# Choosing head 0's experts alone at the start of each layer's retrieval, head 1's one quarter chunk later

## The chip, the cores and the metric

One core of one Trainium2 chip runs the whole program, so every time is that of this one core. The metric is the device time of one execution in microseconds (us), lower is better. Engines are named as in the profile: PE (TensorE), DVE (VectorE), ACT (ScalarE), POOL (GpSimd, which here issues the gathers) and SP (SyncE, which issues the weight loads).

## The reference

Two trunk layers run over 256 latent tokens and, in the first layer, 256 context tokens, all with 1,024 features in f32. Each layer has a mixer (attention, in layer 0 with pooling beside it) and then a PEER channel mixer, which fetches single-neuron experts from tables of 16,384 rows. The change touches the PEER part only:

```python
q = (xc @ w_q).reshape(PEER_CHUNK, PEER_HEADS, PEER_DKEY)          # 8 heads of 256
s1 = einsum('chd,nd->chn', q[..., :128], keys1)                    # 128 scores each
s2 = einsum('chd,nd->chn', q[..., 128:], keys2)
v1, i1 = top_k(s1, 16); v2, i2 = top_k(s2, 16)
sv, si = top_k(v1[:, None] + v2[None, :], 16)                      # 16 experts of 256 pairs
idx = i1[si // 16] * 128 + i2[si % 16];  g = softmax(sv)
a = gelu(einsum('chkd,cd->chk', u_tab[idx], xc))
out = einsum('chk,chkd->cd', g * a, v_tab[idx])
```

Per token and head 16 rows of `u_tab` and 16 of `v_tab` are fetched, 4 KB each.

## The kernel before, in words

Tokens are worked in tiles of 128 (tiles 0 and 1 are latent, 2 and 3 context). Layer 0 retrieves for tiles 2, 3, 0, 1 in this order, layer 1 for 0 and 1. One head of one tile is a **chunk**: 16 gathers of u rows and 16 of v rows, each of 128 rows x 4 KB = 0.52 MB, issued by POOL (L609). A chunk is cut in four **quarter steps** of four experts. Layer 0 has 128 steps, layer 1 has 64.

Everything that one layer needs beside the gathers is written out by hand in one list, `SCHEDULE` (L242). Every engine walks this same list in its order and executes only the items that concern it, so the list fixes each engine's order and an engine that waits holds everything behind it. A layer is: a front (`front0`, `front1`: the mixer up to the transposed, normed tokens HT), then `first_choice` (L116), then `gather_stages` (L101), which lays the quarter steps out and puts the items of `fills0` and `fills1` behind the step whose number they carry.

The items around the change:

- `("score", l, tiles, heads)` for a pair of heads and both tiles. PE makes the products Q of head a with 32 recorded matmuls (L1365), then Q of head b, then R of each (L1373, scores against the two key tables). R of a head needs ACT's copy of its Q into QS (L1109); ACT copies R into SC (L1115). The w_q weights of a pair are two blocks of 1 MB, brought by SP (L582) into the three slots of WR in turn. The next block for a slot is issued when the last Q of the pair that used it is made.
- `("xin", l, tile)`: eight transposes (L1151) that put the tile's tokens in PSUM for the dot products.
- `("topk", l, tile, q, part)` for pair q on DVE. Part 0 finds the 16 best of 128 in four lists (two heads, two sides: L679, L682, L686) and marks the scores as used. Part 1 forms 50 candidates per head (L930) and picks 16. Then ACT takes exp (L1119). Part 2 turns positions into expert numbers with three passes over 128 x 1600 (L943, L946, L948), expands them (L714), **waits for ACT's exp**, and writes IDX and the weights WG (L957), which signals `chosen`. ACT's exp stands in ACT's order at part 2.
- `("ixT", ...)` and `("ixD", ...)`: PE and DVE transpose the chosen numbers into IDV for the v gathers.
- `("experts", l, tile, h, q)`: DVE makes four dot products (L693), 1.22 us each; POOL issues four u gathers of this chunk and four v gathers of the chunk before; PE adds four v rows of the chunk before (L1165).
- `("weights", ...)` behind the last step of a chunk: gelu on ACT (L1124), the product on DVE (L978), PE's spread (L1397).

u and v have a ring of 8 places each. With gathers and dot products both counted from 0, POOL may issue u gather n only when dot product n - 8 is made, and v gather n likewise when row n - 8 is summed on PE. At the start of chunk c it also waits for `chosen` of the pair that holds the head:

```python
if q == 0:
    pool.wait_ge(chosen.sem, chosen.at("topk", l, tile, h // 2))
    if c > 32 * l:
        turned(l, c - 1)
```

In the list before, `first_choice` is score (0, 1), xin, the three parts of pair 0's choice, two small items (layer 0), score (2, 3). Then fills at step 0: ixT of pair 0, score (4, 5), part 0 of pair 1; step 1: ixD, part 1; step 2: bc (layer 0), part 2; step 3: ixT of pair 1 and, in layer 0, two normA (L789); step 4: score (6, 7), ixD, and in layer 0 two normB (L803). The first chunk has no v gathers beside it. Below, u16 is the first u gather of chunk 1 and v12 the 13th v gather of chunk 0, issued in step 7.

Of the kernel before, what the change touches and what calls it, by code (L numbers as in the profile page):

```python
# [35 lines left out]
EARLY_ROWS = (3, 5, 7, 10, 12, 14)  # L36
EPS = 1e-6
# [16 lines left out]
ORDER = ((2, 3, 0, 1), (0, 1))  # L54

# [20 lines left out]
def att_wide(f, l, st, start, n):  # L76

    for i in range(n):
        f.setdefault(start + i + 3, []).append(("attV", l, st, i))
        f.setdefault(start + i + 2, []).extend([("attR", l, st, i), ("attB", l, st, i), ("attC", l, st, i)])  # L80
        f.setdefault(start + i + 1, []).append(("attM", l, st, i))
        f.setdefault(start + i, []).append(("attA", l, st, i))


def choose(f, l, tile, q, steps):

    for n, item in zip(steps, [("topk", l, tile, q, p) for p in range(3)] + [("ixT", l, tile, q), ("ixD", l, tile, q)]):
        f.setdefault(n, []).append(item)
# [27 lines left out]
def first_choice(l, tiles, then=()):  # L116

    t = ORDER[l][0]
    return [("score", l, tiles, (0, 1)), ("xin", l, t), ("topk", l, t, 0, 0), ("topk", l, t, 0, 1), ("topk", l, t, 0, 2), *then,
            ("score", l, tiles, (2, 3))]  # L120


def front0():
    ctx = (2, 3)
    s = [("prep",), ("ada", 0, 0), ("ada", 0, 1), ("adaT", 0, 0), ("adaD", 0, 0)]
# [10 lines left out]
    s += att_close(0, CTX, 0, 12, {2: [("ada", 0, 9)], 3: [("adaT", 0, 8)], 4: [("adaD", 0, 8), ("adaT", 0, 9)], 5: [("adaD", 0, 9)],  # L136
                                   8: [("bc", 0, CTX, G1)]})
    s += [("out", 0, ctx, 0), ("outD", 0, ctx, 0), ("out", 0, ctx, 1), ("outD", 0, ctx, 1), ("normA", 0, 2, 2), ("normA", 0, 2, 3),
          ("ada", 0, 10), ("ada", 0, 11), ("normB", 0, 2, 2), ("normB", 0, 2, 3), ("hT", 0, 2, ctx),
          ("adaT", 0, 10), ("adaT", 0, 11)]  # L140
    return s + first_choice(0, ctx, [("adaD", 0, 10), ("adaD", 0, 11)])


def fills0():
    ctx, lat = (2, 3), (0, 1)
    f = {}
    put(f, 0, ("ixT", 0, 2, 0), ("score", 0, ctx, (4, 5)))
    put(f, 1, ("ixD", 0, 2, 0))
    put(f, 2, ("bc", 0, CTX, G2))
    put(f, 4, ("score", 0, ctx, (6, 7)))  # L150
    choose(f, 0, 2, 1, (0, 1, 2, 3, 4))
    choose(f, 0, 2, 2, (6, 7, 8, 9, 10))
    choose(f, 0, 2, 3, (11, 12, 13, 14, 15))
    choose(f, 0, 3, 0, (16, 17, 18, 19, 20))
    choose(f, 0, 3, 1, (21, 22, 23, 24, 25))
    choose(f, 0, 3, 2, (28, 30, 32, 33, 34))
    choose(f, 0, 3, 3, (36, 38, 39, 40, 41))
# [16 lines left out]
    put(f, 25, ("tqk", 0, 1, "q"), ("tqk", 0, 1, "k"))
    put(f, 27, ("bc", 0, LAT, G1))
    att_wide(f, 0, LAT, 28, 12)
    out_blocks(f, 0, lat, 43)
    put(f, 48, ("normA", 0, 2, 0), ("normA", 0, 2, 1))
    put(f, 49, ("normB", 0, 2, 0), ("normB", 0, 2, 1))
    put(f, 50, ("hT", 0, 2, lat))  # L180
    for h, n in zip(range(0, PH, 2), (51, 54, 58, 62)):
        put(f, n, ("score", 0, lat, (h, h + 1)))
    choose(f, 0, 0, 0, (53, 54, 55, 56, 57))
    choose(f, 0, 0, 1, (58, 59, 60, 61, 62))
    put(f, 60, ("bc", 0, LAT, G2))
    choose(f, 0, 0, 2, (66, 68, 70, 71, 72))
    choose(f, 0, 0, 3, (74, 76, 78, 79, 80))
    choose(f, 0, 1, 0, (81, 82, 83, 84, 85))
    choose(f, 0, 1, 1, (87, 88, 89, 90, 91))
    choose(f, 0, 1, 2, (93, 94, 96, 97, 98))  # L190
    choose(f, 0, 1, 3, (104, 105, 106, 107, 108))
# [21 lines left out]
def front1():  # L213
    lat = (0, 1)
    s = [("normA", 1, 1, 1), ("normB", 1, 1, 1), ("hT", 1, 1, (1,)), ("in", 1, 2, (1,)),
         ("rope", 1, 1, "k", 1), ("rope", 1, 1, "k", 2), ("in", 1, 0, (1,)), ("tqk", 1, 1, "k")]
    s += att_close(1, LAT, 0, 16, {0: [("in", 1, 1, (1,))], 2: [("rope", 1, 1, "q", 1)], 3: [("rope", 1, 1, "q", 2)], 4: [("tqk", 1, 1, "q")]})
    s += [("out", 1, lat, 0), ("outD", 1, lat, 0), ("out", 1, lat, 1), ("outD", 1, lat, 1), ("normA", 1, 2, 0), ("normA", 1, 2, 1),
          ("normB", 1, 2, 0), ("normB", 1, 2, 1), ("hT", 1, 2, lat)]
    return s + first_choice(1, lat)  # L220


def fills1():
    lat = (0, 1)
    f = {}
    put(f, 0, ("ixT", 1, 0, 0), ("score", 1, lat, (4, 5)))
    put(f, 1, ("ixD", 1, 0, 0))
    put(f, 4, ("score", 1, lat, (6, 7)))
    put(f, 7, ("bc", 1, LAT, G2))
    choose(f, 1, 0, 1, (0, 1, 2, 3, 4))  # L230
    choose(f, 1, 0, 2, (8, 9, 10, 11, 12))
# [14 lines left out]
def wide(l, st):  # L246
    return (l, st) == (0, LAT)
# [7 lines left out]
def work_order():  # L255

    w = []
    for i, s in enumerate(SCHEDULE):
# [65 lines left out]
def block_slots():  # L324

    early = BLOCKS.index(("score", 0, (2, 3), (0, 1), 0))
    slots, users, turn = [], {}, 0
    for i, name in enumerate(BLOCKS):  # L330
# [27 lines left out]
def program(nc, t):  # L358
# [3 lines left out]
    with es:  # L362
# [3 lines left out]
        def sem(name):  # L366
# [23 lines left out]
              for rows in ((H[:, 0, :], SCR[:, 1024:2048], RING[:, 0, :], RING[:, 1, :]), (H[:, 0, :], SCR[:, 0:1024]))]  # L390
# [66 lines left out]
        blk_in = [sem(f"blk{i}") for i in range(WSLOTS + len(EARLY_ROWS))]  # L457
# [84 lines left out]
        def _(sp):  # L542
# [13 lines left out]
            for i, name in enumerate(BLOCKS):  # L556
# [27 lines left out]
            sp.wait_ge(*evac(("out", 1, (0, 1), D // CW - 1)))  # L584
# [8 lines left out]
        def _(pool):  # L593
# [56 lines left out]
        def _(dve):  # L650
# [61 lines left out]
            def expand(out, rows, nh):  # L712
# [5 lines left out]
            norm_after = {(0, 2, 2): ("hT", 0, 1, (2, 3), 3), (0, 2, 3): ("hT", 0, 1, (2, 3), 3),  # L718
                          (0, 1, 0): ("hT", 0, 2, (2, 3), 3), (0, 1, 1): ("hT", 0, 2, (2, 3), 3),
# [3 lines left out]
                          (1, 2, 0): ("attC", 1, LAT, 15), (1, 2, 1): ("attC", 1, LAT, 15),  # L723
                          (1, 3, 0): ("hT", 1, 2, (0, 1), 3), (1, 3, 1): ("hT", 1, 2, (0, 1), 3)}

            for s in SCHEDULE:
# [146 lines left out]
                elif kind == "attR":  # L873
# [8 lines left out]
                    p = PR[l, st][:, 0 if wide(l, st) else i % 2, :, :]  # L882
# [573 lines left out]
```

## Time and profile before

| | us |
|---|---|
| median of 3 runs | 2599.86 (2599.45 to 2604.96) |
| the profiled execution | 2602.37 |
| its span, first to last instruction | 2600.5 |
| busy PE / DVE / ACT / POOL | 1412.3 / 1536.5 / 335.9 / 1486.3 |
| time 0 to the first gather of layer 0 | 219.8 |
| layer 1's first gather | 1899.4 |

The profiled execution took 2602.37 us, of which 1.9 us lie around the span. Times in the profile count from the start of the span. It runs in four stretches: the front of layer 0, its gathers (to about 1720), the front of layer 1, its gathers. A line of the timeline gives start, duration, engine, line, operation and tiles, and in brackets how long the engine was idle before and what ended that. In a table of windows the numbers behind the stretch are its length, then for PE, PEld, DVE, ACT and POOL the busy time and count, and last the granted PE clock as a share of full speed, the DMA engines' busy share and their rate in GB/s.

### The profile page before, as it was taken

What the parts mean: (1) busy time and instruction counts of PE and PEld (TensorE: products, weight loads), DVE (VectorE), ACT (ScalarE), POOL (GpSimd) and SP (SyncE); (2) the same over time, 40 slices, a digit from 0 to 9 for tenths busy, and PEclk for the clock granted to TensorE, in tenths of its full rate; (3) what the DMA queues carried; (4) which work ended last, traced back from release to release, by engine and by line L of the source; (5) the groups of instructions that cost most, each with busy time, mean ns of one, the idle gap of its engine ahead of it and who ended that gap; (6) DMA issues with size and microseconds to landing.
All of it is one profiled execution on the core that took longest, in us unless ns stands there. A gap on an engine that the chain in (4) does not pass through costs nothing.

```text
span 2600.5 us, 21455 instructions
## 1 busy us (share of the span) xinstructions
PE 1412.3 (54%) x6942; PEld 631.2 (24%) x6942; DVE 1536.5 (59%) x3968; ACT 335.9 (13%) x660; POOL 1486.3 (57%) x1546
## 2 busy tenths in 40 slices
PE   7896763466656654455334533359865334343333
PEld 3456420123314331112101101027553000000000
DVE  1336769769755656555665655417186776477452
ACT  2321101122201100010101000015111000000000
POOL 0003767777766675655677667610047777777773
PEclk8998886777777876667665866679977556665576
DMA  9716999999999999999999999951279999999997
GB/s 348 259 49 248 406 406 408 409 409 373 392 406 407 406 406 405 404 405 402 404 406 409 405 405 409 381 175 34 86 289 396 409 409 409 409 409 405 410 410 263
DMA packets 282573, 928.49 MB, mean 357 GB/s; under 512 B 27600, under 2 KB 28384, under 8 KB 282208
## 3 DMA queue, kind: packets, MB, share of 16 engines
q0 software_dynamic: 221184, 805.40, 78.4%
q1 hardware_dynamic: 61280, 121.73, 12.8%
q8 instruction: 57, 0.93, 0.1%
q14 instruction: 52, 0.43, 0.0%
HBM read 925.98 MB, written 1.05 MB: 356 GB/s over the span
## 4 chain that ended last, share of the span: by engine, by line
DMA 31%; PE 23%; POOL 22%; DVE 11%; issue 10%; ACT 2%; SPq 1%; DVEq 0%; POOLq 0%; ACTq 0%
POOL RING L609 22%; DMA RING<-in_p_v,IDV 22%; DMA RING<-in_p_u,IDX 8%; PE acc L1165 7%; PE wk L1227 4%; PE wk L1365 4%; DVE RING L693 4%; PE wk L1350 3%; PE wk L1151 1%; PE wk L1309 1%; PE acc L1267 1%; DVE TI L682 1%; DMA RING<-in_ada_w 1%; ACT HT L1021 1%; DVE TV L679 1%
## 5 line engine op out<-in xcount | busy, mean ns | idle before, releaser
L693 DVE SCALAR_TENSOR_TENSOR RING<-RING,acc 128x1024 f32<-128x1024 f32 x768 | 920.5, 1220 | 570.1 <-DMA RING<-in_p_u,IDX 521.9
L1165 PE MATMUL acc<-RING,ST 128*32 128x512 f32 x3072 | 616.5, 946 | 1010.5 <-DMA RING<-in_p_v,IDV 1007.8
L609 POOL DMA_INDIRECT RING<-in_p_u,IDX x768 | 738.8, 962 | 669.3 <-DVE WG L957 404.3
L609 POOL DMA_INDIRECT RING<-in_p_v,IDV x768 | 746.0, 971 | 426.8 <-PE acc L1165 220.3
L1165 PEld LDWEIGHTS acc<-RING,ST 128*32 128x32 f32 x3072 | 121.3, 148 | 1403.0 <-issue 1388.2
L1365 PE MATMUL wk<-HT,WR 128*128 128x256 f32 x768 | 183.8, 404 | 25.8 <-DMA WR<-in_p_w_q 23.7
L1365 PEld LDWEIGHTS wk<-HT,WR 128*128 128x128 f32 x768 | 155.9, 205 | 59.1 <-issue 33.1
L1227 PE MATMUL wk<-WR,HT 128*128 128x512 f32 x256 | 117.2, 615 | 6.0 <-DMA WR<-in_o_w_in 3.8
L1124 ACT ACTIVATE GA<-A 128x16 f32<-128x16 f32 x48 | 10.3, 215 | 713.6 <-DVE RING L693 713.5
L1397 PE MATMUL wk<-SELW,WE 128*128 128x512 f32 x96 | 71.8, 839 | 39.4 <-DVE WE L714 39.4
L1126 ACT ACTIVATE ST<-wk 128x512 f32<-128x512 f32 x48 | 28.7, 597 | 380.7 <-PE wk L1397 380.7
L679 DVE MAX8 TV<-SCR 128x8 f32<-128x128 f32 x192 | 41.9, 281 | 52.7 <-ACT SCR L1115 51.2
L1227 PEld LDWEIGHTS wk<-WR,HT 128*128 128x128 f32 x256 | 49.7, 197 | 71.4 <-issue 64.0
L693 DVE DVE_READ_ACCUMULATOR RING<-RING,acc 128x1 f32 x768 | 63.3, 82 | 0.0
L707 DVE TENSOR_TENSOR acc<-acc,BC 128x1024 f32<-128x1024 f32 x6 | 7.4, 1233 | 93.9 <-PE acc L1165 93.9
L1151 PE MATMUL wk<-ident,SCR 128*128 128x128 f32 x272 | 43.1, 303 | 30.8 <-DVE SCR L884 25.8
L682 DVE FIND_INDEX8 TI<-TV,SCR 128x8 uint32<-128x128 f32 x192 | 51.2, 285 | 0.0
L978 DVE TENSOR_TENSOR WT<-GA,WG 128x16 f32<-128x16 f32 x48 | 8.6, 179 | 71.3 <-ACT GA L1124 71.3
L901 DVE TENSOR_TENSOR wk<-wk,BC 128x512 f32<-128x512 f32 x12 | 7.8, 695 | 70.8 <-PE wk L1350 70.8
L860 DVE TENSOR_REDUCE STM<-acc 128x2 f32<-128x1024 f32 (+1 forms) x28 | 27.9, 997 | 34.4 <-PE acc L1273 22.7
L1109 ACT ACTIVATE QS<-wk 128x512 f32<-128x512 f32 x24 | 14.3, 597 | 251.7 <-PE wk L1365 251.7
L1397 PEld LDWEIGHTS wk<-SELW,WE 128*128 128x128 f32 x96 | 19.8, 257 | 107.5 <-issue 59.3
(177 smaller groups left out, 1529.6 us busy)
## 6 DMA issues: line engine op xcount, KB each, us to landing
WR<-in_ada_w SPq DMA_DIRECT2D x31, 1024.0 KB, 15.9
WR<-in_p_w_q SPq DMA_DIRECT2D x24, 1024.0 KB, 9.6
RING<-in_ada_w SPq DMA_DIRECT2D x17, 1024.0 KB, 12.1
WR<-in_o_w_in SPq DMA_DIRECT2D x14, 1024.0 KB, 12.5
RING<-in_p_u,IDX POOLq DMA_INDIRECT x768, 11.9
RING<-in_p_v,IDV POOLq DMA_INDIRECT x768, 11.7
WR<-in_e_w_in SPq DMA_DIRECT2D x8, 1024.0 KB, 13.1
WR<-in_e_w_out SPq DMA_DIRECT2D x7, 1024.0 KB, 12.8
```

Source lines behind the costliest of these rows:

```text
L609: pool.indirect_dma_start(out=ring[:, n % NU, :], out_offset=None, in_=tables[table], in_offset=bass.IndirectOffsetOnAxis(ap=rows, axis=0) ...
L679: op(nc.vector.max(out=vals[:, h:h + 8], in_=rows))
L682: op(nc.vector.max_index(out=idxs[:, h:h + 8], in_max=vals[:, h:h + 8], in_values=rows))
L693: nc.vector.scalar_tensor_tensor(out=U[:, s % NU, :], in0=U[:, s % NU, :], scalar=1.0, in1=acc[:, 1, :], op0=ALU.mult, op1=ALU.mult, accum ...
L860: op(nc.vector.tensor_reduce(out=m[:, 0, :], in_=att_scores(name), axis=AX.X, op=ALU.max))
L1126: taken(nc.scalar.activation(ST[:, c % 2, :, :].rearrange("p s n -> p (s n)"), bank(("wT", c)), ACT.Copy), ("wT", c))
L1151: return nc.tensor.transpose(out, in_, ident[0:k, 0:k])
L1165: ins = nc.tensor.matmul(acc[32 * g:32 * g + 32, 0, hf * 512:hf * 512 + 512], ST[:, c % 2, s, :], V[:, s % NV, hf * 512:hf * 512 + 512], s ...
L1227: ins = nc.tensor.matmul(bank(s, a), HT[:, 4 * jh + jj, tile * P:tile * P + P], w[:, jj, :], start=(jh == 0 and jj == 0), stop=(jh == 1 an ...
L1350: ins = nc.tensor.matmul(bank(s, a), YT[l][tile][:, 4 * jh + jj, :], w[:, jj, :], start=(jh == 0 and jj == 0), stop=(jh == 1 and jj == 3))
L1365: ins = nc.tensor.matmul(o[:, half * n:half * n + n], w[j // 4][:, j % 4, cols], HT[:, j, tiles[0] * P:tiles[0] * P + n], start=(j == 0), ...
L1397: done(nc.tensor.matmul(o, WE[:, c % 2, :], SELW[:, :, :].rearrange("p s n -> p (s n)"), start=True, stop=True))
```

## The change

The unit of choice becomes a tuple of heads. For the first tile of each layer `choices` gives (0,), (1,), (2, 3), (4, 5), (6, 7); for every other tile the pairs as before. The score item is split too: `score (0,)` makes Q0 and R0, `score (1,)` makes Q1 and R1 from the same two weight blocks. The list around it, before and after:

| place | before | after |
|---|---|---|
| first_choice | score (0,1), xin, choice (0,1) parts 0-2, (adaD 10, 11), score (2,3) | score (0), xin, choice (0) parts 0-2, score (1), (adaD 10, 11), score (2,3) |
| step 0 | ixT (0,1), score (4,5), choice (2,3) part 0 | ixT (0), choice (1) parts 0 and 1, score (4,5) |
| step 1 | ixD (0,1), choice (2,3) part 1 | ixD (0), choice (1) part 2 |
| step 2 | (bc), choice (2,3) part 2 | ixT (1), choice (2,3) part 0, (bc) |
| step 3 | ixT (2,3), (normA x2) | ixD (1), choice (2,3) part 1, (normA x2) |
| step 4 | score (6,7), ixD (2,3), (normB x2) | choice (2,3) part 2, score (6,7), (normB x2) |
| steps 5, 6 | | ixT (2,3), ixD (2,3) |

In layer 0 the later choices of tiles 2 and 3 up to step 25 begin one step later, from (28, 30, ...) on all are unchanged; in layer 1 those from pair (4, 5) on are unchanged. The broadcast `bc` of layer 0's first gate moves inside the context attention from pass 8 to pass 5. The diff also carries a switch ALONE, False for both layers, whose branches are not taken. Its core:

```diff
+ALONE = (False, False)
+HEAD_FIRST = True
+def choices(l, tile):
+    pairs = [(h, h + 1) for h in range(0, PH, 2)]
+    return [(0,), (1,)] + pairs[1:] if HEAD_FIRST and tile == ORDER[l][0] else pairs
...
 def first_choice(l, tiles, then=()):
     t = ORDER[l][0]
-    return [("score", l, tiles, (0, 1)), ("xin", l, t), ("topk", l, t, 0, 0), ("topk", l, t, 0, 1), ("topk", l, t, 0, 2), *then,
-            ("score", l, tiles, (2, 3))]
+    heads = choices(l, t)[0]
+    s = [("score", l, tiles, heads), ("xin", l, t), *[("topk", l, t, heads, p) for p in range(3)]]
+    return s + [("score", l, tiles, (1,))] * HEAD_FIRST + [*then, ("score", l, tiles, (2, 3))]
+def next_choices(f, l, t):
+    heads = choices(l, t)
+    put(f, 0, ("ixT", l, t, heads[0]))
+    put(f, 1, ("ixD", l, t, heads[0]))
+    if HEAD_FIRST:
+        put(f, 0, ("topk", l, t, (1,), 0), ("topk", l, t, (1,), 1))
+        put(f, 1, ("topk", l, t, (1,), 2))
+        put(f, 2, ("ixT", l, t, (1,)))
+        put(f, 3, ("ixD", l, t, (1,)))
+        choose(f, l, t, (2, 3), (2, 3, 4, 5, 6))
...
-                                   8: [("bc", 0, CTX, G1)]})
+                                               5: [("adaD", 0, 9), ("bc", 0, CTX, G1)]})
...
-    put(f, 0, ("ixT", 0, 2, 0), ("score", 0, ctx, (4, 5)))
-    put(f, 1, ("ixD", 0, 2, 0))
+    next_choices(f, 0, 2)
...
+        KEPT["score", _l, _tiles, (1,)] = ("score", _l, _tiles, (0,))
+LAST_USE = {first: last for last, first in KEPT.items()}
...
         def block_used(name):
 
+            name = LAST_USE.get(name[:-1], name[:-1]) + name[-1:]
...
-                        pool.wait_ge(chosen.sem, chosen.at("topk", l, tile, h // 2))
+                        pool.wait_ge(chosen.sem, chosen.at(*choice(l, tile, h)))
...
-                        k50 = [P, 2 * TOPK, NCAND]
+                        k50 = [P, nh * TOPK, NCAND]
...
                 elif kind == "topk" and s[4] == 2:
                     act.wait_ge(shifted.sem, shifted.at(*s[:4]))
-                    nc.scalar.activation(SV[:, :, :], SV[:, :, :], ACT.Exp).then_inc(texp.sem, 1)
+                    sv = SV[:, s[3][0] % 2:s[3][-1] % 2 + 1, :]
+                    nc.scalar.activation(sv, sv, ACT.Exp).then_inc(texp.sem, 1)
```

`KEPT` says that score (1,) loads no blocks of its own, and `block_used` that the slots of score (0,) come free only when Q1 is made. All tiles of the choice (TV, TI, SV, ...) keep their shapes; a single head works on its half.

## Rows read from the trace of the kernel before

**Rows 1.** The page: span, DMA rate in 40 slices, chain that ended last by engine
```profile
span 2600.5 us, 21455 instructions
...
GB/s 348 259 49 248 406 406 408 409 409 373 392 406 407 406 406 405 404 405 402 404 406 409 405 405 409 381 175 34 86 289 396 409 409 409 409 409 405 410 410 263
...
DMA 31%; PE 23%; POOL 22%; DVE 11%; issue 10%; ACT 2%; SPq 1%; DVEq 0%; POOLq 0%; ACTq 0%
```
**Rows 2.** Table of windows at the two entries into the gathers
```profile
235.00:250.00 15.00, 15.00 (x73) 13.20 (x73) 14.48 (x77) 1.41 (x3) 4.93 (x5) 0.95 0.98 356
...
255.00:290.00 35.00, 23.35 (x110) 17.01 (x114) 32.93 (x75) 4.96 (x9) 26.15 (x25) 0.76 1.03 408
...
1930.00:1935.00 5.00, 2.33 (x19) 2.09 (x17) 4.93 (x6) 3.19 (x5) 3.78 (x5) 1.00 0.85 282
...
1970.00:1980.00 10.00, 1.80 (x20) 0.46 (x16) 5.30 (x10) 0.21 (x1) 7.49 (x8) 0.69 0.95 325
```
**Rows 3.** Timeline of PE, layer 0: score (0,1), xin, score (2,3), score (4,5)
```profile
184.84 15.77 PE L1365 MATMUL wk<-HT,WR 128*128 128x256 f32 x64 [0.71 <-ACT HT L1021]
...
202.35 1.04 PE L1151 MATMUL acc<-ident,HT 128*128 128x128 f32 x8
206.08 15.51 PE L1365 MATMUL wk<-HT,WR 128*128 128x256 f32 x64 [2.69 <-DMA WR<-in_p_w_q]
...
233.30 15.56 PE L1365 MATMUL wk<-HT,WR 128*128 128x256 f32 x64 [9.51 <-DMA WR<-in_p_w_q]
```
**Rows 4.** Timeline of ACT, layer 0: copy of Q0, two exps, last copy of score (4,5)
```profile
193.74 0.60 ACT L1109 ACTIVATE QS<-wk 128x512 f32<-128x512 f32 x1 [8.95 <-PE wk L1365]
...
212.91 0.23 ACT L1119 ACTIVATE SV<-SV 128x32 f32<-128x32 f32 x1 [8.45 <-DVE SV L938]
...
250.74 0.60 ACT L1115 ACTIVATE SCR<-wk 128x512 f32<-128x512 f32 x1 [0.36 <-PE wk L1373]
...
253.02 0.22 ACT L1119 ACTIVATE SV<-SV 128x32 f32<-128x32 f32 x1
```
**Rows 5.** Windows of the first choice's parts 0, 1 and 2
```profile
203.25:208.87 5.62, 2.93 (x9) 2.26 (x8) 5.43 (x34) 1.20 (x1) 0.00 (x0) 0.71 0.84 321
208.90:212.87 3.97, 3.97 (x20) 3.50 (x19) 3.73 (x33) 0.00 (x0) 0.00 (x0) 0.98 0.00 0
212.91:219.51 6.60, 6.60 (x33) 5.80 (x32) 6.43 (x10) 0.82 (x2) 0.00 (x0) 1.00 0.00 0
```
**Rows 6.** Groups by line and shape, one of the three passes of part 2
```profile
L943 DVE TENSOR_TENSOR OHR<-PF,IOF 128x1600 f32<-128x1600 f32 x1 | 1.8, 1824 | 0.0
```
**Rows 7.** Timeline of POOL, layer 0: the first gather, u16, v12
```profile
219.80 1.09 POOL L609 DMA_INDIRECT RING<-in_p_u,IDX  x1 [217.45 <-DVE WG L957]
...
251.26 0.93 POOL L609 DMA_INDIRECT RING<-in_p_u,IDX  x1 [4.44 <-DVE RING L693]
...
291.44 0.94 POOL L609 DMA_INDIRECT RING<-in_p_v,IDV  x1 [2.97 <-PE acc L1165]
```
**Rows 8.** Timeline of DVE, layer 0: first dot product of steps 2 and 3
```profile
249.23 1.22 DVE L693 SCALAR_TENSOR_TENSOR RING<-RING,acc 128x1024 f32<-128x1024 f32 x1
...
260.55 1.22 DVE L693 SCALAR_TENSOR_TENSOR RING<-RING,acc 128x1024 f32<-128x1024 f32 x1
```
**Rows 9.** Timeline, layer 1: scores, step 2's first dot, u16, last copy, v12
```profile
1885.64 17.10 PE L1365 MATMUL wk<-HT,WR 128*128 128x256 f32 x64 [2.65 <-DMA WR<-in_p_w_q]
...
1913.81 16.68 PE L1365 MATMUL wk<-HT,WR 128*128 128x256 f32 x64 [8.87 <-DMA WR<-in_p_w_q]
...
1927.11 1.22 DVE L693 SCALAR_TENSOR_TENSOR RING<-RING,acc 128x1024 f32<-128x1024 f32 x1
...
1929.14 0.94 POOL L609 DMA_INDIRECT RING<-in_p_u,IDX  x1 [4.44 <-DVE RING L693]
...
1932.37 0.60 ACT L1115 ACTIVATE SCR<-wk 128x512 f32<-128x512 f32 x1 [0.36 <-PE wk L1373]
...
1970.17 0.94 POOL L609 DMA_INDIRECT RING<-in_p_v,IDV  x1 [5.32 <-PE acc L1165]
```

More of the change, by code:

```diff
@@ L73, in att_close, with att_wide, choice, choose @@
     return s + [("attC", l, st, n - 1), ("attV", l, st, n - 1)]
[L76 to L87, printed above, removed]
+def att_wide(f, l, st, start, lo, hi):
+    for i in range(lo, hi):
+        n = start + i - lo
+        f.setdefault(n + 3, []).append(("attV", l, st, i))
+        f.setdefault(n + 2, []).extend([("attR", l, st, i), ("attB", l, st, i), ("attC", l, st, i)])
+        f.setdefault(n + 1, []).append(("attM", l, st, i))
+        f.setdefault(n, []).append(("attA", l, st, i))
+def choices(l, tile):
+    pairs = [(h, h + 1) for h in range(0, PH, 2)]
+    return [(0,), (1,)] + pairs[1:] if HEAD_FIRST and tile == ORDER[l][0] else pairs
+def choice(l, tile, h):
+    return ("topk", l, tile, next(heads for heads in choices(l, tile) if h in heads))
+def choose(f, l, tile, heads, steps):
+    for n, item in zip(steps, [("topk", l, tile, heads, p) for p in range(3)] + [("ixT", l, tile, heads), ("ixD", l, tile, heads)]):
         f.setdefault(n, []).append(item)
@@ L146, in fills0 @@
     f = {}
-    put(f, 0, ("ixT", 0, 2, 0), ("score", 0, ctx, (4, 5)))
-    put(f, 1, ("ixD", 0, 2, 0))
+    next_choices(f, 0, 2)
     put(f, 2, ("bc", 0, CTX, G2))
[L150 to L157, printed above, removed]
+    late = 0
+    if ALONE[0]:
+        late = 7
+        first, second = (2,), (3,)
+        att_wide(f, 0, CTX, 1, 6, 12)
+        put(f, 4, ("score", 0, first, (4, 5)))
+        put(f, 7, ("score", 0, first, (6, 7)))
+        choose(f, 0, 2, (4, 5), (8, 9, 10, 11, 12))
+        out_blocks(f, 0, second, 10)
+        put(f, 14, ("normA", 0, 2, 3))
+        put(f, 15, ("normB", 0, 2, 3))
+        put(f, 16, ("hT", 0, 2, second))
+        choose(f, 0, 2, (6, 7), (14, 15, 16, 17, 18))
+        for heads, n in zip(((6, 7), (0, 1), (2, 3), (4, 5)), (17, 18, 20, 22)):
+            put(f, n, ("score", 0, second, heads))
+        choose(f, 0, 3, (0, 1), (20, 21, 22, 23, 24))
+        choose(f, 0, 3, (2, 3), (30, 31, 32, 33, 34))
+        choose(f, 0, 3, (4, 5), (35, 36, 37, 39, 40))
+        choose(f, 0, 3, (6, 7), (41, 42, 43, 44, 45))
+    else:
+        put(f, 0, ("score", 0, ctx, (4, 5)))
+        put(f, 4, ("score", 0, ctx, (6, 7)))
+        choose(f, 0, 2, (4, 5), (7, 8, 9, 10, 11))
+        choose(f, 0, 2, (6, 7), (12, 13, 14, 15, 16))
+        choose(f, 0, 3, (0, 1), (17, 18, 19, 20, 21))
+        choose(f, 0, 3, (2, 3), (22, 23, 24, 25, 26))
+        choose(f, 0, 3, (4, 5), (28, 30, 32, 33, 34))
+        choose(f, 0, 3, (6, 7), (36, 38, 39, 40, 41))
     put(f, 3, ("normA", 0, 1, 0), ("normA", 0, 1, 1))
@@ L174, in fills0 @@
[L174 to L181, printed above, removed]
+        put(f, late + n, ("in", 0, c, lat))
+    for tile, n in zip(lat, (14, 19)):
+        for part in range(3):
+            put(f, late + n + part, ("rope", 0, tile, "qk", part))
@@ new lines, in fills0 @@
+    for g in range(4):
+        put(f, late + 20 + g, ("poolA", LAT, g))
+        put(f, late + 24 + g, ("poolB", LAT, g))
+    put(f, late + 23, ("tqk", 0, 0, "q"), ("tqk", 0, 0, "k"))
+    put(f, late + 25, ("tqk", 0, 1, "q"), ("tqk", 0, 1, "k"))
+    put(f, late + 27, ("bc", 0, LAT, G1))
+    att_wide(f, 0, LAT, late + 28, 0, 12)
+    out_blocks(f, 0, lat, late + 43)
+    put(f, late + 48, ("normA", 0, 2, 0), ("normA", 0, 2, 1))
+    put(f, late + 49, ("normB", 0, 2, 0), ("normB", 0, 2, 1))
@@ L182, in fills0 @@
+    put(f, late + 50, ("hT", 0, 2, lat))
+    for h, n in zip(range(0, PH, 2), (58, 60, 63, 66) if late else (51, 54, 58, 62)):
         put(f, n, ("score", 0, lat, (h, h + 1)))
-    choose(f, 0, 0, 0, (53, 54, 55, 56, 57))
-    choose(f, 0, 0, 1, (58, 59, 60, 61, 62))
     put(f, 60, ("bc", 0, LAT, G2))
[L186 to L190, printed above, removed]
@@ L213, in front1 @@
 def front1():
[L214 to L219, printed above, removed]
@@ L220, in front1 @@
-    return s + first_choice(1, lat)
+    lat, second = (0, 1), (1,)
+    first = (0,) if ALONE[1] else lat
+    s = [("normA", 1, 1, 1), ("normB", 1, 1, 1), ("hT", 1, 1, second), ("in", 1, 2, second),
+         ("rope", 1, 1, "k", 1), ("rope", 1, 1, "k", 2)]
+    if ALONE[1]:
+        s += [("tqk", 1, 1, "k")] + att_close(1, LAT, 0, 8, {})
+    else:
+        s += [("in", 1, 0, second), ("tqk", 1, 1, "k")]
+        s += att_close(1, LAT, 0, 16, {0: [("in", 1, 1, second)], 2: [("rope", 1, 1, "q", 1)], 3: [("rope", 1, 1, "q", 2)], 4: [("tqk", 1, 1, "q")]})
@@ L223, in fills1 @@
+    s += [("out", 1, first, 0), ("outD", 1, first, 0), ("out", 1, first, 1), ("outD", 1, first, 1),
+          *[("normA", 1, 2, t) for t in first], *[("normB", 1, 2, t) for t in first], ("hT", 1, 2, first)]
+    return s + first_choice(1, first, [("in", 1, 0, second), ("in", 1, 1, second)] if ALONE[1] else [])
 def fills1():
-    lat = (0, 1)
+    first, second = (0,), (1,)
     f = {}
-    put(f, 0, ("ixT", 1, 0, 0), ("score", 1, lat, (4, 5)))
-    put(f, 1, ("ixD", 1, 0, 0))
-    put(f, 4, ("score", 1, lat, (6, 7)))
+    next_choices(f, 1, 0)
@@ L309 @@
 BANKS, BEFORE = work_banks()
+KEPT = {}
+for _l, _first, _second in ((0, (2,), (3,)), (1, (0,), (1,))):
+    if ALONE[_l]:
+        KEPT["score", _l, _second, (6, 7)] = ("score", _l, _first, (6, 7))
+    if HEAD_FIRST:
+        _tiles = next(s[2] for s in SCHEDULE if s[:2] == ("score", _l) and s[3] == (0,))
+        KEPT["score", _l, _tiles, (1,)] = ("score", _l, _tiles, (0,))
+LAST_USE = {first: last for last, first in KEPT.items()}
 def block_order():
@@ L315, in block_order @@
     for s in SCHEDULE:
-        if s[0] in ("ada", "in", "out", "score"):
+        if s[0] in ("ada", "in", "out", "score") and s not in KEPT:
             o += [s + (jh,) for jh in range(2)]
@@ L324, in block_slots @@
 def block_slots():
-    early = BLOCKS.index(("score", 0, (2, 3), (0, 1), 0))
-    slots, users, turn = [], {}, 0
+    early = next(i for i, name in enumerate(BLOCKS) if name[0] == "score")
+    late, end = AT["in", 0, 2, (0, 1)], AT["in", 1, 2, (1,)]
+    slots, users, idle = [], {}, {s: (-1, s) for s in (*range(WSLOTS), YSLOT, XSLOT)}
     for i, name in enumerate(BLOCKS):
@@ L333, in block_slots @@
         else:
-            slot, turn = turn % WSLOTS, turn + 1
+            last = AT[LAST_USE.get(name[:-1], name[:-1])]
+            more = [YSLOT] * (ALONE[0] and last < late) + [XSLOT] * (ALONE[1] and AT[name[:-1]] >= end)
+            slot = min((*range(WSLOTS), *more), key=lambda s: idle[s])
+            idle[slot] = (last, i)
         u = users.setdefault(slot, [])
@@ L1367, in _ @@
                         done(ins)
-                    for a, h in enumerate(heads):
+                    for h in heads:
                         pe.wait_ge(*evac(s + ("Q", h)))
```

230 lines of the change are left out of this document (136 added, 94 removed).

## The prediction

> **What bounds the kernel now.** I read the page first. The DMA rate stands at about 405 GB/s over both gather stretches and falls only in the two fronts, and no engine holds the chain alone: DMA, PE and POOL share it [rows 1]. A gather is 0.52 MB, so 408 GB/s [rows 2] makes 1.28 us each. Inside the gathers the kernel runs at the DMA's pace. A start of the gathers that comes earlier is worth its whole lead only if the DMA then stays fed, so the question is what happens in the first 70 us of each stretch.
>
> The windows there show the entry. In layer 0 the rate is 356 for 15 us before the second chunk's gathers come in, then 408 [rows 2]. The second chunk's first gather, u16, goes out at 251.26, 31.5 us behind the first one, and POOL had waited 4.44 us for a dot product [rows 7]. v12 at 291.44 had waited for PE. In layer 1 the same two gathers show 4.44 and 5.32 us [rows 9], and the rates 282 and 325 [rows 2] are these gaps. So u16 and v12 are the two gates of the entry. Whatever moves them moves the rest of the layer, which is fed from there on.
>
> The timelines of PE and ACT show what stands before the gates. Three pairs of heads pass PE one after another: their products take 15.5 to 15.8 us a pair, and the second and third wait for w_q blocks [rows 3]. In the kernel before, ACT's second exp comes at 253.02, behind the last copy of score (4,5) at 250.74 [rows 4]. That cost nothing: DVE was on its own work and did not need the exp until late in part 2.
>
> **The change, part by part.**
>
> *The first choice comes earlier.* Q0's copy ends at 194.34 [rows 4]. R0 is half of a small block of products; I take 1.0 us, like xin's 1.04 [rows 3], two hand-overs of 0.2 (an estimate) and a copy of 0.60. DVE starts at 196.5 instead of 203.25 [rows 5]: 6.75 us. Of part 0, 5.62 us, the list passes halve: 3.1. Of part 1, 3.97 us, the candidate builds stay; bounds are 2.0 and 3.97, I take 3.0, since half its instructions stay. Part 2 has three passes of 1.82 [rows 6], each halved: 6.60 - 2.7 = 3.9. The choice takes 10.0 instead of 16.3. **The first gather goes out at 206.9 instead of 219.80, 12.9 us earlier**, and likewise in layer 1.
>
> *The scores behind it come later.* Before, Q1 followed Q0 without a gap and was made at 184.84 + 15.77 = 200.6. Now R0 and xin stand between: R0 ends at 195.6, xin at 196.7, and Q1 (6.9 us, from 193.74 to 200.6) at 203.5. That is 2.9 us later, with nothing to hide it, because Q1 frees the slots for the next blocks. ACT's exp for head 0 is due at 202.6, before Q1 is made, so it doesn't hold Q1's copy. The block for score (2,3) lands as before 5.5 us after Q1 (206.08 - 200.6), so Q3 is made at 203.5 + 5.5 + 15.5 = 224.5.
>
> *The block for score (4,5).* SP issues it when Q3 is made. Before, that was 206.08 + 15.51 = 221.6, and PE started at 233.30: a landing of 11.7 us beside the gathers [rows 3]. The same load with no gathers took 5.5. After the change some of the early gathers have landed by 224.5, but u10 to u15 are still under way or being issued. I take 9, nearer to the loaded row, and keep 5.5 and 11.7.
>
> By the Trainium skill, page "DMA: Bandwidth & Descriptors", section on queues, rings and completion order, each DMA engine takes turns between the queues that have work; by this rule a block of 2.6 us would take 5.1, the landing would be 8.1, and the sum below would be 1.8 us smaller.
>
> *The new wait, the main term.* Head 1's part 2 now stands at step 1, and u16 needs its result. Its exp is in ACT's list behind all four copies of score (4,5). From the start of that score to the end of its last copy are 251.34 - 233.30 = 18.0 us [rows 3, 4]. Then come a hand-over of 0.2, the exp of 0.22 and the rest of part 2 (6.60 - 3 x 1.82 = 1.1 lies outside the passes, about 0.7 of it behind the exp). Head 1 is chosen at 224.5 + 9 + 18.0 + 0.4 + 0.7 = 252.6. DVE would be there far sooner: from the first gather to step 2's first dot product were 249.23 - 219.80 = 29.4 us [rows 7, 8], now with 3.5 less for the halved parts 0 and 1, so 232.8, plus 3.2 of part 2: 236.0. **DVE stands still from about 236 to 252**, and behind it in its list are the dot products of step 2. Only u0 to u15 can be out by then, 20.6 us of DMA work, and the DMA runs nearly dry. Step 2 starts at 252.6 instead of 249.23: 3.4 us later. The lead of 12.9 is gone.
>
> *What follows.* Step 2 now holds part 0 of choice (2,3), 5.62, where it held a part 2 of 6.60. Step 3 starts 1.0 us sooner after step 2, so the lag is 2.4 when chunk 0's weights are made; PE's sums, score (6,7) and v12 stand behind these. Layer 0: **+2.4 us**.
>
> *Layer 1* by the same steps: Q3 at 1885.64 + 17.10 + 2.9 = 1905.6; landing 9 (before 11.1); 1932.97 - 1913.81 = 19.2 to the last copy; 1.1. Head 1 is chosen at 1934.9, against 1927.11 for the first dot product of step 2 [rows 9]: 7.8 later, minus 1.0. **+6.8 us.** It is more than in layer 0 because DVE had reached step 2 sooner there and PE needed longer for the same products.
>
> *The rest at nothing.* xin, the added small DVE instructions (about thirty more for two single heads) and the smaller ixT lie in DVE's or PE's wait; without that cover they are some 4 us. Later choices that move one step have several steps before their gathers. The bc moved inside the context attention is the same work. Choice (2,3) now fills steps 2 to 4 beside normA and normB in layer 0; if POOL finds the dot product of step 5 late there, up to 3 us.
>
> **The sum**: 2602.4 for the profiled execution + 2.4 + 6.8 = 2611.6. It stands 2.5 above the median of the runs, so against that median **2609**. With landings of 5.5 it is -1.1 + 3.3 = +2.2 (2602), with 11.7 and 11.1 +5.1 + 8.9 = +14 (2614).
>
> **The rivals.**
>
> *Landings as if unloaded* (2602). For it: gathers begin 12.9 us sooner, so more have landed when the block is asked for. Against: the ring's second eight go out at just that time. Chance 0.2, within 0.2% (5.2 us, about what a measurement can tell from no change).
>
> *The lead is kept* (faster, 2574). The DMA is the resource at its limit [rows 1], and all its gathers start 12.9 us sooner, twice. This decides if head 1 is chosen before DVE reaches its wait, at about 236. Then u16 follows without a gap and 25.8 us are saved, or part of it. Against: PE's products for two pairs, 15.5 + 15.6, end no sooner than 240 from a start at 209, even with no wait for a block. It needs the exp not to be behind the copies as I read the list. Chance 0.12.
>
> The skill's page "Perfetto Trace Analysis", section on the most-contended engine, says to improve the engine in most use first; by that rule a sooner start of the DMA's work is a gain, and the time would be that of this rival. The trace agrees that the DMA is in most use.
>
> *Later still* (2618). The lag of the forecast with loaded landings, and DVE too full in steps 2 to 4 of layer 0, so that u24 and u28 are late while the DMA has nothing queued: 14 + 4. For it: 5.62, 3.97 and 6.60 us now lie in three successive steps with four dot products each (4.7 us, from 260.55 - 249.23 - 6.60), where a step of eight gathers gives 10.2 us. Chance 0.1.
>
> *The split doesn't work as said*: both heads are still chosen where the pair was. Then nothing moves; this is held in the first rival.
>
> **How the numbers follow.** Forecast 0.58, unloaded landings 0.2, later still 0.1, lead kept 0.12. Faster is the kept lead: 0.12. Same: the unloaded landings, and none of the forecast: 0.2. Slower: 0.68. The range leaves out the kept lead and the ends of the others: from 2598, the quick landings less 4 us for what I set at nothing, to 2618.
>
> **What the profile would show.** First gather at 207 and, in layer 1, 12.9 us before its old distance from the front; Q1's copy about 3 us later; one idle time on DVE of 13 to 19 us in step 1, ahead of the sum of the exps and released by ACT; POOL idle over 20 us before u16; a DMA rate under half of 356 in the 12 us before u16. Step 2 at 250 to 255. If DVE shows no such wait, the forecast is wrong in its main term; if the wait is there and the time is still shorter, v12 is no gate and the early gathers were worth their bytes.

## The result and the profile after

The changed kernel took 2610.36 us (median of 11 runs, 2606.79 to 2612.83) beside 2603.5 for the kernel before on the same chip: the ratio is 1.0030, with a 95% interval of 1.0021 to 1.0039. It is slower by 5.5 to 10.2 us. The ratios leave out two executions that ran far slower than their kernel's others, one of e3 (3092.44 us) and one of e4 (2768.51 us). The span of the profiled execution grew from 2600.5 to 2605.6.

The page's rate line shows where the two kernels part: the 4th slice is a little fuller (253 for 248) and the 5th emptier (384 for 406). A slice is 65 us long, and at layer 1's entry that is too coarse: the 30th slice, which holds the first gathers and the wait, has 297 for 289.

```profile
GB/s 349 258 49 253 384 405 408 409 409 366 395 406 407 406 405 405 404 405 403 407 409 408 404 407 409 381 175 33 72 297 396 409 409 409 410 409 409 410 409 256
```

The timeline of PE in layer 0 answers to [rows 3]. Q0 now stands alone, R0 waits 0.69 us for ACT's copy, and Q1 ends at 203.1 instead of 200.6. Score (2,3) starts 2.5 us later, and score (4,5) 2.5 us sooner than before, since its block landed 6.5 us after Q3 and not 11.7.

```profile
184.62 8.86 PE L1475 MATMUL wk<-HT,WR 128*128 128x256 f32 x32 [0.70 <-ACT HT L1129]
194.17 1.16 PE L1483 MATMUL wk<-KT,QS 128*128 128x128 f32 x8 [0.69 <-ACT QS L1217]
...
196.04 7.07 PE L1475 MATMUL wk<-HT,WR 128*128 128x256 f32 x32
...
208.55 15.74 PE L1475 MATMUL wk<-HT,WR 128*128 128x256 f32 x64 [3.60 <-DMA WR<-in_p_w_q]
...
230.79 16.81 PE L1475 MATMUL wk<-HT,WR 128*128 128x256 f32 x64 [4.53 <-DMA WR<-in_p_w_q]
```

The timeline of ACT shows head 1's exp directly behind the last copy of score (4,5). In [rows 4] the exp of the next pair stood behind the copies of bc, and nobody waited for it.

```profile
249.49 0.60 ACT L1223 ACTIVATE SCR<-wk 128x512 f32<-128x512 f32 x1 [0.36 <-PE wk L1483]
249.98 0.21 ACT L1228 ACTIVATE SV<-SV 128x16 f32<-128x16 f32 x1
```

The timeline of DVE, layer 0 and then layer 1: the sum of the exps waits 17.49 and 18.11 us, and step 2's first dot product stands behind it. The bracket is the idle time before the line.

```profile
250.22 0.17 DVE L1060 TENSOR_REDUCE SM<-SV 128x1 f32<-128x16 f32 x1 [17.49 <-ACT SV L1228]
...
250.91 1.22 DVE L797 SCALAR_TENSOR_TENSOR RING<-RING,acc 128x1024 f32<-128x1024 f32 x1
...
1933.84 0.17 DVE L1060 TENSOR_REDUCE SM<-SV 128x1 f32<-128x16 f32 x1 [18.11 <-ACT SV L1228]
...
1934.52 1.22 DVE L797 SCALAR_TENSOR_TENSOR RING<-RING,acc 128x1024 f32<-128x1024 f32 x1
```

The timeline of POOL: the first gather of layer 0, u16, u24, u28 and v12, then u16 and v12 of layer 1. They answer to [rows 7, 9]. The first gather came 13.1 us sooner; POOL then stood still for 21.8 and 22.4 us, where it had waited 4.44. In layer 0 v12 no longer waits for PE (2.97 us before): POOL waits for dot products instead, 2.10 us ahead of u24 and 1.41 ahead of u28, and comes to v12 late without a wait there.

```profile
206.68 1.09 POOL L713 DMA_INDIRECT RING<-in_p_u,IDX  x1 [204.33 <-DVE WG L1065]
...
252.94 0.94 POOL L713 DMA_INDIRECT RING<-in_p_u,IDX  x1 [21.77 <-DVE RING L797]
...
275.20 0.94 POOL L713 DMA_INDIRECT RING<-in_p_u,IDX  x1 [2.10 <-DVE RING L797]
...
288.27 0.94 POOL L713 DMA_INDIRECT RING<-in_p_u,IDX  x1 [1.41 <-DVE RING L797]
...
293.24 0.94 POOL L713 DMA_INDIRECT RING<-in_p_v,IDV  x1 [0.30 <-issue]
...
1936.55 0.94 POOL L713 DMA_INDIRECT RING<-in_p_u,IDX  x1 [22.38 <-DVE RING L797]
...
1974.83 0.94 POOL L713 DMA_INDIRECT RING<-in_p_v,IDV  x1 [2.36 <-PE acc L1274]
```

The table of windows for the 15 us before u16 in each layer, to be held against 356 and 282 in [rows 2]: the DMA engines carried 77 and 62 GB/s.

```profile
237.00:252.00 15.00, 13.52 (x75) 12.08 (x74) 1.68 (x5) 2.49 (x5) 0.00 (x0) 1.00 0.23 77
...
1918.00:1933.00 15.00, 15.00 (x75) 13.21 (x73) 0.00 (x0) 1.79 (x3) 0.00 (x0) 0.96 0.17 62
```

So the 13 us of lead were spent between u15 and u16. To compare the kernels further on, this table counts from the first product of the layer's first score (184.84 and 1864.53 before, 184.62 and 1867.28 after; the other kernels are read in the same way from their traces). The last column is the time to the layer's last v gather. There is one profile per kernel, and the stretch of layer 0 differs by 9.3 us between two kernels with the same list there (1522.0 in e8, 1531.4 in e10), so the last column is coarse.

| kernel | u16, layers 0 / 1 | v12, layers 0 / 1 | last v, layers 0 / 1 |
|---|---|---|---|
| before | 66.4 / 64.6 | 106.6 / 105.6 | 1526.8 / 717.8 |
| after | 68.3 / 69.3 | 108.6 / 107.6 | 1529.8 / 719.9 |
| exp ahead (e1) | 51.2 / 51.0 | 97.1 / 97.1 | 1521.5 / 709.4 |
| e3 | 73.4 / 71.3 | 111.2 / 109.3 | 1532.2 / 721.3 |
| after with a fourth place (e4) | 69.7 / 55.7 | 110.0 / 94.0 | 1537.5 / 707.6 |
| combined (e7) | 51.7 / 52.1 | 97.2 / 90.4 | 1524.0 / 703.3 |
| e9 | 51.6 / 52.2 | 97.5 / 96.5 | 1530.6 / 709.7 |

### The profile page after: what moved, and what is told of

Read it like the earlier page. It is cut to its first block, busy times and chain, and to the rows that moved or that the text cites. A ratio compares the mean times of both kernels' runs of the same rounds, so it can differ in the third digit from the quotient of the medians.

```text
span 2605.6 us, 21523 instructions
## 1 busy us (share of the span) xinstructions
PE 1429.9 (55%) x6942; PEld 636.2 (24%) x6942; DVE 1543.4 (59%) x4024; ACT 338.9 (13%) x664; POOL 1483.2 (57%) x1546
## 4 chain that ended last, share of the span: by engine, by line
DMA 32%; PE 26%; POOL 21%; issue 9%; DVE 8%; ACT 2%; SPq 1%; POOLq 0%; DVEq 0%; ACTq 0%
DMA RING<-in_p_v,IDV 25%; POOL RING L713 21%; PE acc L1274 8%; PE wk L1475 6%; DMA RING<-in_p_u,IDX 6%; PE wk L1336 4%; DVE RING L797 3%; PE wk L1460 3%; PE wk L1260 1%; DMA WR<-in_p_w_q 1%; PE wk L1419 1%; PE acc L1376 1%; PE wk L1483 1%; DMA RING<-in_ada_w 1%; ACT HT L1129 1%
## 5 line engine op out<-in xcount | busy, mean ns | idle before, releaser
L1274 PE MATMUL acc<-RING,ST 128*32 128x512 f32 x3072 | 623.2, 954 | 994.0 <-DMA RING<-in_p_v,IDV 989.9
L1233 ACT ACTIVATE GA<-A 128x16 f32<-128x16 f32 x48 | 10.3, 215 | 736.1 <-DVE RING L797 736.0
L1086 DVE TENSOR_TENSOR WT<-GA,WG 128x16 f32<-128x16 f32 x48 | 8.6, 179 | 69.3 <-ACT GA L1233 69.3
L1260 PEld LDWEIGHTS wk<-ident,SCR 128*128 128x128 f32 x272 | 34.4, 157 | 47.5 <-DVE SCR L989 37.4
## 6 DMA issues: line engine op xcount, KB each, us to landing
WR<-in_e_w_out SPq DMA_DIRECT2D x7, 1024.0 KB, 14.1
```

Of the source, the lines that this page charges most:

```text
L1260: return nc.tensor.transpose(out, in_, ident[0:k, 0:k])
L1274: ins = nc.tensor.matmul(acc[32 * g:32 * g + 32, 0, hf * 512:hf * 512 + 512], ST[:, c % 2, s, :], V[:, s % NV, hf * 512:hf * 512 + 512], s ...
```

## The experiments

All edits are to the changed kernel. Each ratio is to the kernel before, on the same chip.

### e1: the exp ahead of score (4,5)

```diff
-        put(f, 0, ("score", 0, ctx, (4, 5)))
+        put(f, 1, ("score", 0, ctx, (4, 5)))
...
-        put(f, 0, ("score", 1, (0, 1), (4, 5)))
+        put(f, 1, ("score", 1, (0, 1), (4, 5)))
```

The order of instructions differs on ACT alone, once in each layer: the exp of head 1 changes places with four copies.

Expected: 

> Score (4,5) moves from step 0 to step 1, behind head 1's part 2; only ACT's order changes: head 1's exp stands ahead of the four copies of score (4,5). Theory (the wait on that exp holds DVE, and this costs the lead): DVE's 17.5 us wait is gone, step 2 begins at about 233.5 in layer 0 and u16 goes out at 235 to 236; v12, which PE's list holds behind score (4,5), chunk 0's weights and score (6,7), comes near 280 instead of 292; each layer gains 8 to 11 us on the kernel before, in all 2580 to 2588. Rival (DMA bytes or PE's list set the entry, the exp only fills time that is there anyway): DVE's wait moves to a dot product or to the weights, u16 comes early but the time stays within 4 us of the kernel before.

Measured: 2589.05 us, ratio 0.9954 (0.9942 to 0.9967). That is 13 us faster than before, some 20 faster than the changed kernel, and 1 us outside the range of 2580 to 2588 that its theory gave; the rival expected it within 4 us of the kernel before. The timeline of ACT in layer 0 shows the exp at 227.91 instead of 249.98:

```profile
227.91 0.21 ACT L1228 ACTIVATE SV<-SV 128x16 f32<-128x16 f32 x1
```

The timeline of POOL in the same run: u16 at 235.59, and then 8.34 us of idle time ahead of u24.

```profile
235.59 0.94 POOL L713 DMA_INDIRECT RING<-in_p_u,IDX  x1 [4.19 <-DVE RING L797]
...
263.50 0.93 POOL L713 DMA_INDIRECT RING<-in_p_u,IDX  x1 [8.34 <-DVE RING L797]
```

The timeline of DVE: 5.95 us for the gelu of chunk 0, which ACT reaches only behind the copies of score (4,5) and of bc.

```profile
254.65 0.17 DVE L1086 TENSOR_TENSOR WT<-GA,WG 128x16 f32<-128x16 f32 x1 [5.95 <-ACT GA L1233]
```

This settles the main question. The work, PE's list and the split are the same, and only the place of one 0.2 us instruction moved. The wait on it costs about 20 us, and the split itself is worth 13. About half of the 25.8 us of lead reaches the end: u16 is 15.3 and 13.6 us sooner, v12 only 9.5 and 8.5. The two layers lose the rest in different places. In layer 0 POOL waits for dot products, 8.34 us ahead of u24 and 1.42 ahead of u28, and v12 then follows without a wait (0.31). In layer 1 it waits 2.58 ahead of u24 and 7.53 for PE's sums ahead of v12.

### e2 and e8: the side edits

e2 switches the split off and keeps the rest. e8 also puts the later choices of layer 0 back on their steps, so that only the moved bc is left.

```diff
-HEAD_FIRST = True
+HEAD_FIRST = False
...
-        choose(f, 0, 2, (4, 5), (7, 8, 9, 10, 11))
+        choose(f, 0, 2, (4, 5), (6, 7, 8, 9, 10))
```

(The second hunk, and the same for the three choices behind it, is e8's alone.)

Expected, e2: 

> The changed program with the split switched off: pair (0,1) is scored and chosen as before, the bc in pass 5 and the later choices of layer 0 one step later stay. Theory: these side edits cost nothing, within 1.5 us of the kernel before. Rival (the side edits carry part of the 7 us): over 3 us slower than before.

Measured: 2604.45 us, 1.0006 (0.9998 to 1.0015).

Expected, e8: 

> Split off and the later choices back on their steps, so that only the bc in pass 5 of the context attention is left of the change. Theory A: no difference from before within 1 us, and 1 to 3 us faster than the run with the split off that kept the shifted steps. If the bc is what costs: 1 to 3 us slower than before.

Measured: 2601.5 us, 0.9996 (0.9987 to 1.0005). The bc costs nothing, and the two together cannot be told from the kernel before. The 2.6 us between their ratios are at the edge of what the runs can tell.

### e5 and e6: the later choices alone

e5 puts those steps back in the changed kernel, e6 in e1.

Expected, e5: 

> The changed kernel with one side edit undone: in layer 0 the later choices of tiles 2 and 3 go back to the steps of the kernel before (pair (4,5) at 6 to 10, and so on). In the profiles all four kernels that carry this edit fall about 4 us behind between the 64th and the 96th v gather of layer 0, on top of what the entry cost. Theory A (side edit costs about 4 us there and gives some back at the entry): 1.5 to 4 us faster than the changed kernel, so 4 to 6 us slower than before. Theory B (the wait alone makes all of the loss, the step at v64 is in the program either way): the time of the changed kernel within 1 us.

Measured: 2609.16 us, 1.0027 (1.0016 to 1.0037) beside 1.0030 for the changed kernel. Theory B holds. The 4 us that I had read from the profiles between the 64th and the 96th v gather don't reach the end.

Expected, e6: 

> Head 1's exp ahead of score (4,5) and the later choices of layer 0 on their old steps, without the fourth place. Beside the run with the exp ahead (0.9954 of before) it shows the steps alone, beside the combined kernel (0.9935) the place alone. If the steps cost nothing: 0.9950 to 0.9958. If they cost 3 us: 0.9940 to 0.9946, and the place is then worth under 2 us once the exp is out of the way.

Measured: 2588.38 us, 0.9950 (0.9937 to 0.9963) beside 0.9954 for e1. The same answer: the steps cost nothing that can be measured.

### e3: later dot products without a lead

```diff
-HEAD_FIRST = True
+HEAD_FIRST = False
...
-        choose(f, l, t, (2, 3), (0, 1, 2, 3, 4))
+        choose(f, l, t, (2, 3), (0, 0, 1, 2, 3))
```

Expected: 

> Split off, but the choice of pair (2,3) has its parts at steps 0, 0 and 1, so that its exp stands behind score (4,5) and DVE waits for it ahead of step 2, with no head start. DVE waits some 12 to 15 us; step 2 begins 3 us later than before in layer 0 and 7 in layer 1, but step 2 then holds no part of a choice, so that chunk 0's weights come 3 us earlier in layer 0 and at the same time in layer 1. If u16 is the gate that counts: 3 + 7, 10 us slower than before. If the weights and v12 are the gate: 0 to 3 us faster than before.

Measured: 2611.16 us, 1.0040 (1.0027 to 1.0053). The wait on the exp did not occur, so in this the expectation was wrong: the exp came at 252.44, and DVE was in the three passes of part 2 until 255. These passes now stood ahead of step 2, so that u16 came 7.0 and 6.7 us later. Chunk 0's gelu came at 265.48, where it was before (265.24). In layer 1, counted from the first product, it came at 78.7 and before at 78.6. So the run answers the second half of the question. With the weights on time and u16 late in both layers, the kernel lost 9 us: **u16 is a gate of its own**, and v0 to v3, issued behind it, come late with it. PE now waits for the first v rows, 5.09 us in layer 0 (before 0.61) and 5.37 in layer 1 (before 0.84); score (6,7) stands behind their sums in PE's list, and v12 was 4.6 and 3.7 late. The timeline of PE in layer 0:

```profile
273.45 3.64 PE L1274 MATMUL acc<-RING,ST 128*32 128x512 f32 x16 [5.09 <-DMA RING<-in_p_v,IDV]
```

### e4 and e10: a fourth place for weight blocks in layer 1

```diff
-            more = [YSLOT] * (ALONE[0] and last < late) + [XSLOT] * (ALONE[1] and AT[name[:-1]] >= end)
+            more = [YSLOT] * (ALONE[0] and last < late) + [XSLOT] * (AT[name[:-1]] >= end)
```

e4 is this alone; e10 is the same on e8, without the split.

Expected, e4: 

> The changed kernel with a fourth place for weight blocks in layer 1 (the dead context rows of X), so that the blocks of scores (2,3) and (4,5) are asked for one pair sooner. Theory (the landing of the block is part of the chain to head 1's exp): in layer 1 PE runs the three scores without the waits of 3.5 and 6 us, head 1's exp comes about 9.5 us sooner, at 1924, and step 2 at 1925; DVE's wait shrinks from about 18 to 8 us; the kernel is 4 to 9 us faster than the changed one. Rival (the entry's pace comes from elsewhere): the exp is sooner and the time is the changed kernel's, within 2 us.

Measured: 2602.05 us, 0.9997 (0.9988 to 1.0006), 8 us below the changed kernel's ratio. PE ran score (4,5) without a gap behind score (2,3), and in layer 1 DVE's wait fell from 18.11 to 3.64 us, where some 8 were expected:

```profile
1931.70 0.17 DVE L1060 TENSOR_REDUCE SM<-SV 128x1 f32<-128x16 f32 x1 [3.64 <-ACT SV L1228]
```

u16 of layer 1 came 13.6 us sooner than in the changed kernel (55.7 instead of 69.3).

Expected, e10: 

> The fourth place for weight blocks in layer 1 on the kernel without the split (only the bc in pass 5 is left of the change). In the changed kernel this place was worth 8 us. If those 8 us came through head 1's exp, which hangs on score (4,5), they can't come here, since DVE never waits for that exp: within 2 us of the kernel before, at most 3 faster by chunk 0's weights. If the place is worth 8 us in itself (a shorter front or scores of layer 1): 6 to 10 us faster than before, and the reading of the run with the split falls.

Measured: 2604.55 us, 1.0014 (1.0004 to 1.0025): no gain, if anything a small loss. So the 8 us came through u16, which hung on the exp, and the exp on score (4,5) and its block.

### e7 and e9: what is left when the exp is ahead

e7 is e6 with the fourth place. e9 takes e7 and moves both later scores:

```diff
-        put(f, 1, ("score", 0, ctx, (4, 5)))
+        put(f, 3, ("score", 0, ctx, (4, 5)))
...
-        put(f, 4, ("score", 0, ctx, (6, 7)))
+        put(f, 8, ("score", 0, ctx, (6, 7)))
```

(and the same two in layer 1)

Expected, e7: 

> Head 1's exp ahead of score (4,5), the later choices of layer 0 back on their steps, and the fourth place for weight blocks in layer 1. Three separate costs by the theory, so they should add: against the run with the exp ahead alone (13 us faster than before) about 2 more from the steps and 2 to 8 more from layer 1's blocks, less there than the 8 seen with the wait, since the exp no longer hangs on them and only chunk 0's weights, behind ACT's copies of score (4,5), still do: 2578 to 2586. If the block's landing counted only through the exp, the slot brings nothing: 2587.

Measured: 2584.93 us, 0.9935 (0.9921 to 0.9948). It is the fastest kernel here, 16.6 us faster than before and some 25 faster than the changed one. Beside e6 the place brings about 4 us more, though the two intervals overlap. The traces show where: v12 of layer 1 comes 90.4 us after the first product, in e6 97.8, and POOL's wait for PE's sums ahead of it is 2.40 us instead of 7.82.

Expected, e9: 

> As the combined kernel, and score (4,5) goes to step 3 behind chunk 0's weights, score (6,7) to step 8. With the exp ahead, DVE still waited 5.95 us in layer 0 and 2.94 in layer 1 for ACT's gelu of chunk 0 behind the copies of score (4,5), and POOL 8.3 us for a dot product ahead of u24. Theory (PE's and ACT's place of score (4,5) is the next gate): those waits go, u24 comes some 6 us sooner in layer 0, and 2 to 6 us are gained on the combined kernel. Rival (the sums of v rows then stand behind the same 16 us of products, so that v8 waits instead): same time within 2 us, or slower.

Measured: 2600.63 us, 0.9995 (0.9986 to 1.0004). It is 16 us slower than e7. The theory's first step came true: in layer 0 u24 went out 73.9 us after the first product, where e7 had it at 79.2. Two waits took more than that back. The first is the rival's. POOL waits for PE's sums ahead of v8, which now stand behind score (4,5), 7.01 us in layer 0 and 8.97 in layer 1:

```profile
271.27 0.94 POOL L713 DMA_INDIRECT RING<-in_p_v,IDV  x1 [7.01 <-PE acc L1274]
```

v12 came no sooner in layer 0 (97.5 instead of 97.2) and 6 us later in layer 1.

The second wait nobody had named, and it is the trap of this whole change over again. In layer 0 score (6,7) now stands at step 8 ahead of part 2 of choice (4,5), which is at step 8 too. So the exp of that choice stands in ACT's list behind the four copies of score (6,7). DVE finished the passes of part 2 at 312.2, the last copy began at 333.36, and the exp came at 335.27. The timelines of DVE and POOL:

```profile
335.53 0.18 DVE L1060 TENSOR_REDUCE SM<-SV 128x2 f32<-128x32 f32 x1 [23.35 <-ACT SV L1228]
...
337.76 0.94 POOL L713 DMA_INDIRECT RING<-in_p_u,IDX  x1 [18.69 <-DVE RING L797]
```

The 33rd v gather then stood 4.0 us behind that of the kernel before (348.8), where e7's stood 10.0 ahead of it. In layer 1 choice (4,5) has its part 2 at step 10, and DVE's only wait for an exp there is 5.71 us, with u28 behind it going out at once; the sums alone make v12 late. So e9 tests the place of score (4,5) cleanly in layer 1 only. How its loss in layer 0 is divided between the two waits is not shown.

## Why the prediction was right

The time fell where it was forecast (2609; 2610.36), by the mechanism that was forecast; the sizes of single terms were less exact than the sum. That the two times lie 1.4 us apart is partly luck. The forecast stood on 2599.86 for the kernel before, and beside the changed kernel that measured 2603.5. The change itself was forecast at +9.2 us and measured at +7.8 by the ratio (5.5 to 10.2).

- *The first choice comes earlier*: right. First gather at 206.68 (forecast 206.9), the choice 10.3 us long from DVE's start at 196.06 (forecast 10.0).
- *Q1 later by 2.9*: it ended at 203.1 (forecast 203.5). *Landing*: 6.5 and 8.0 us where I took 9. Both lie within the bounds, nearer to the unloaded load than I chose.
- *The new wait, the main term*: right, and shown by e1 and, through another edit, e4. Step 2 began at 250.91 (forecast 252.6) and, with the front's own shift of 2.75 taken off, at 1931.8 in layer 1 (forecast 1934.9). In layer 1, 1.0 of the 3.1 us is the landing; the rest is PE, which needed 15.7 us for score (2,3) instead of 17.1, and 18.5 to the last copy instead of 19.2. DVE reached the wait at 232.7, not 236.0. Before, it had waited 4.82 and 3.70 us and twice 0.8 for the first gathers to land; now it waited 6.06 and 0.34.
- *Layer 0 at +2.4*: near in size (v12 came 2.0 us late against the first product, the layer's stretch grew by 3.0), but by another path, so this was luck. Chunk 0's gelu came only 0.8 us later (266.07, before 265.24), and score (6,7) started 0.2 later (273.21, before 272.97). The sum had put v12 behind these. In fact POOL lost 2.10 and 1.41 us ahead of u24 and u28, which waited for dot products of steps 4 and 5. That is the term set at nothing, with "up to 3 us" if POOL found a dot product late. DVE was without a gap of a microsecond from 250.2 to 293.
- *Layer 1 at +6.8*: **mis-sized**. Against the first product, step 2 began 4.7 us late (forecast 7.8), chunk 0's gelu came 3.8 late (forecast 6.8), u16 4.7 and v12 1.9; the layer's stretch grew by 2.1. In [rows 9] POOL waited 5.32 us for PE ahead of v12, and after the change 2.36: score (6,7) started 3.0 us later but took 14.1 us instead of 15.1. The sum treated v12 as late by as much as chunk 0's weights. It took PE's products at the duration that they had before; the same 64 products took less time where the mean granted clock was higher (17.1 us at 0.82 and 15.7 at 0.89 for score (2,3), 15.1 at 0.93 and 14.1 at 1.00 for score (6,7)).
- *What follows*, that v12 moves with chunk 0's weights alone: wrong as a general step. In e3 the weights were on time and the kernel lost 9 us with u16. In the changed kernel u16 and the weights are late together, so the time alone didn't show the error.
- *The rest at nothing*: for bc and the later choices held by e8 and, within the runs' reach, by e2, e5 and e6. The full steps on DVE in layer 0 were not nothing, as said above.
- *The rival of the kept lead* needed head 1 to be chosen before DVE reached its wait. e1 makes just that, by the order on ACT, and keeps 13 us. The forecast had tied the wait to PE's two scores (not before 240); only ACT's list did so.

The profiled pair differs by 5.0 us, the timed runs by 5.5 to 10.2. Layer 0 has 3.0 of the 5.0 and layer 1 2.1. How the rest of the timed difference is divided stays open.

## What to carry to other kernels

When a unit of work is split so that its first half starts sooner, follow the second half through every engine's list: here one exp of 0.2 us, in its old place behind four copies, took back 20 us, more than the 13 that the split is worth. The same thing happened once more in e9, when a score was moved ahead of another choice's exp: DVE stood still for 23.35 us. An instruction that was harmless because its result wasn't due becomes the bound once the step that needs it moves forward. And before a kernel is given up as slower, move the instruction that the longest new wait names: it may turn the verdict.

## What the runs showed of the hardware

Weight blocks of 1 MB are asked for two at a time, and PE waits for the first of the two. That one landed 5.5 and 5.4 us after the last product of the pair before when no gather was out (score (2,3) before, layers 0 and 1), 11.7 and 11.1 us after it when the first eight gathers were just being issued (score (4,5) before), and 6.5 and 8.0 us after it when the gathers had begun 13 us sooner (score (4,5) after). So an edit that moved the gathers nearly halved the landing of a load that it doesn't touch. How much of the landing each gather costs is not shown.

The same 64 products of a score took 14.1 us at a mean granted clock of 1.00, 15.1 at 0.93, 15.7 at 0.89 and 17.1 at 0.82. Duration times clock is 14.0 to 14.1 in all four, so a price read from one row holds for another place only at the same clock.
